# Three edits in a two-block transformer: mixes in halves and earlier exponentials, GpSimd passes in pieces, expert outputs weighted by VectorE

### Which function is being tuned?

```python
def swa_latent(q, k, v, k_ctx, v_ctx, sink):           # neighborhood_attention: same shape, with a bias instead of the sink
    ...
        s_loc = jnp.where(valid, s_loc, -jnp.inf)
        p = sink_softmax(jnp.concatenate([s_ctx, s_loc], axis=-1), sink).astype(v.dtype)
        return (jnp.einsum('bgrqc,bcgd->bqgrd', p[..., :n_ctx], v_ctx)
                + jnp.einsum('bgrqk,bkgd->bqgrd', p[..., n_ctx:], v_b))

def diff_attention(q, k, v, qc, kc, vc, lam, lam_init, g_sub, need_ctx):
    ...
        p = jax.nn.softmax(s, axis=-1)
        d = p[:, :, 0] - lam * p[:, :, 1]
        return jnp.einsum('bhqk,bkhv->bqhv', d.astype(vb.dtype), vb)

def ec_ffn(h, router_w, w_gate, w_up, w_down):
    ...
    hid = jax.nn.silu(jnp.einsum('becd,edf->becf', xg, w_gate)) * jnp.einsum('becd,edf->becf', xg, w_up)
    y = jnp.einsum('becf,efd->becd', hid, w_down) * top_aff[..., None].astype(h.dtype)
    return jax.vmap(lambda yb, ib: jnp.zeros((n_tok, d), yb.dtype).at[ib.reshape(-1)].add(yb.reshape(-1, d)))(y, idx)
```

### What was edited?

Where a call of `spread_attention` has three score buffers, the mix of a pair is cut into two halves, each placed behind the first group of transposes of one unit, and the exponentials run two units ahead instead of one, with three buffers for them; with two score buffers all stays as it was. In `diff_attention` the first head's queries are scaled by VectorE instead of GpSimd, GpSimd's long passes are cut into pieces, and VectorE's eight reciprocals of the gates become sixteen halves that stand before the combination instead of behind it. In `choice_experts` VectorE scales by affinity and gate in one pass, ScalarE's and GpSimd's passes go, and each set's scatter waits for that set alone.

```diff
+    PARTS = 2 if NBUF > 2 else 1
...
-        prob = [sb(f"prob{j}", [128, NBLK * 128]) for j in range(2)]
+        prob = [sb(f"prob{j}", [128, NBLK * 128]) for j in range(NBUF)]
...
-                def mix(pt):
...
                     bl = blocks(u)
-                    for j, b in enumerate(bl):
+                    cuts = [len(bl) * i // PARTS for i in range(PARTS + 1)]
+                    if half == 0:
+                        pe.wait_ge(taken_a, START + takes_a[first_group[u + 2]])
+                        pe.wait_ge(taken_v, START + takes_v[first_group[u + 2]])
+                        pe.wait_ge(outed, START + pt)
+                        p = work[u][0]
+                        if work[u][2] == 0 and (p == 0 or not v_once):
+                            pe.wait_ge(v_in[p], START + parts_in.get(v_in[p].num, 0))
+                    for j in range(cuts[half], cuts[half + 1]):
                         for a in range(2):
-                            mm = nc.tensor.matmul(mixed[a * DK:(a + 1) * DK, 0:128], v[0 if v_once else work[u][0] % 2][a][:, b, :],
+                            mm = nc.tensor.matmul(mixed[a * DK:(a + 1) * DK, 0:128], v[0 if v_once else work[u][0] % 2][a][:, bl[j], :],
                                                   probT[pt % 2][:, a * len(bl) + j, :], start=(j == 0), stop=(j == len(bl) - 1))
-                    mm.then_inc(mixed_s, 1)
+                    if half == PARTS - 1:
+                        mm.then_inc(mixed_s, 1)
 
                 for u in range(min(NBUF, U)):
                     for i in range(len(pieces(u))):
@@ -1151,9 +1156,10 @@
                             score(nxt, i)
                         if i < len(groups(u)):
                             turn(u, i)
-                        if i == 0 and u % 2 == 0 and u:
-                            mix(u // 2 - 1)
-                mix(PT - 1)
+                        if i == 0 and u >= 2 and u % 2 < PARTS:
+                            mix(u // 2 - 1, u % 2)
+                for half in range(PARTS):
+                    mix(PT - 1, half)
...
-                    if u >= 2:
-                        act.wait_ge(turned, START + first_group[u - 1])
+                    if u >= NBUF:
+                        act.wait_ge(turned, START + first_group[u - NBUF + 1])
...
-                exps(0)
+                for u in range(NBUF - 1):
+                    exps(u)
                 for u in range(U):
                     for g in range(len(groups(u))):
                         if by_act(u, g):
                             take(u, g)
-                    if u + 1 < U:
-                        exps(u + 1)
+                    if u + NBUF - 1 < U:
+                        exps(u + NBUF - 1)
...
-                    if u % 2 == 0 and u:
+                    if u >= 2 and u % 2 == PARTS - 1:
                         out(u // 2 - 1)
...
-                    po.wait_ge(y_ready, START + (e + 1) * YT)
-                    for s in range(NS):
-                        nc.gpsimd.tensor_tensor(y[e % B][s][:, :], y[e % B][s][:, :], gt[s][:, :], ALU.mult).then_inc(gated, 1)
                     if e:
                         po.wait_ge(summed, e * 16 * NS)
-                    po.wait_ge(gated, (e + 1) * NS)
                     for s in range(NS):
+                        po.wait_ge(y_ready, START + e * YT + (2 if s == 0 else YT))
                         po.indirect_dma_start(F, bass.IndirectOffsetOnAxis(ap=sets[s][4][0:sets[s][0], e:e + 1], axis=0), y[e % B][s][:, :], None,
                                               compute_op=ALU.add).then_inc(summed, 16)
...
                 for e in range(E):
-                    raise_gate(e, 0)
-                    if e:
-                        weigh(e - 1)
-                    for f in range(1, KF):
+                    for f in range(KF):
                         raise_gate(e, f)
-                weigh(E - 1)
...
+                def weigh(e):
+                    j = e % B
+                    if e == 0:
+                        ve.wait_ge(gt_in, 16 * NS)
+                    if e >= B:
+                        ve.wait_ge(summed, (e - B + 1) * 16 * NS)
+                    for n, (s, c) in enumerate(chunks):
+                        g = e * YC + n
+                        ve.wait_ge(downed, START + g + 1)
+                        cap, aff = sets[s][0], sets[s][5]
+                        for q in range(QT if c is None else 1):
+                            at_y, n_y = (q * (D // QT), D // QT) if c is None else (c * 512, 512)
+                            nc.vector.scalar_tensor_tensor(y[j][s][:, at_y:at_y + n_y], acc[g % 3][cap * q:cap * (q + 1), 0:n_y], aff[0:cap, e:e + 1],
+                                                           gt[s][:, at_y:at_y + n_y], ALU.mult, ALU.mult).then_inc(y_ready, 1)
+
                 modulate(0)
                 for e in range(E):
                     gate_up(e, 0)
+                    if e:
+                        weigh(e - 1)
                     gate_up(e, 1)
                     if e + 1 < E:
...
                     gate_up(e, 3)
+                weigh(E - 1)
...
                     po.wait_ge(q_in[h], START + 16)
-                    nc.gpsimd.tensor_scalar(q[h % 2][:, :], q[h % 2][:, :], A_DK ** -0.5, None, ALU.mult).then_inc(q_scaled, 1)
+                    for at in range(0, SEQ, SEQ // 4):
+                        part = q[h % 2][:, at:at + SEQ // 4]
+                        nc.gpsimd.tensor_scalar(part, part, A_DK ** -0.5, None, ALU.mult).then_inc(q_scaled, 1)
 
                 def norm(h):
                     po.wait_ge(scaled_up, START + h + 1)
                     po.wait_ge(outed, START + (h + 1) * tiles)
-                    y = YA[:, :, h * A_DV:(h + 1) * A_DV]
-                    nc.gpsimd.tensor_tensor(y, y, roots[:, h * tiles:(h + 1) * tiles].unsqueeze(2).broadcast_to([128, tiles, A_DV]), ALU.mult).then_inc(normed, 1)
-
-                scale(0)
+                    for t in range(0, tiles, 2):
+                        y = YA[:, t:t + 2, h * A_DV:(h + 1) * A_DV]
+                        r = roots[:, h * tiles + t:h * tiles + t + 2]
+                        nc.gpsimd.tensor_tensor(y, y, r.unsqueeze(2).broadcast_to([128, 2, A_DV]), ALU.mult).then_inc(normed, 1)
+
...
-                nc.gpsimd.tensor_scalar(rs[:, :, :], rs[:, :, :], 1.0, None, ALU.add).then_inc(gate_up, 1)
+                for t in range(tiles):
+                    nc.gpsimd.tensor_scalar(rs[:, t, :], rs[:, t, :], 1.0, None, ALU.add).then_inc(gate_up, 1)
...
-                po.wait_ge(gate_inv, START + tiles)
-                nc.gpsimd.tensor_tensor(RG[:, :, :], RG[:, :, :], rs[:, :, :], ALU.mult).then_inc(gate_made, 1)
-                po.wait_ge(gate_made, START + 1)
+                po.wait_ge(gate_inv, START + 2 * tiles)
+                for t in range(tiles):
+                    nc.gpsimd.tensor_tensor(RG[:, t, :], RG[:, t, :], rs[:, t, :], ALU.mult).then_inc(gate_made, 1)
                 po.wait_ge(gain_in, START + 16)
-                g4 = RG[:, :, :].rearrange("p t (h d) -> p (t h) d", d=G_DV)
-                nc.gpsimd.tensor_tensor(g4, g4, go[:, :].unsqueeze(1).broadcast_to([128, tiles * G_HEADS, G_DV]), ALU.mult).then_inc(gate_made, 1)
+                for t in range(tiles):
+                    po.wait_ge(gate_made, START + t + 1)
+                    g4 = RG[:, t, :].rearrange("p (h d) -> p h d", d=G_DV)
+                    nc.gpsimd.tensor_tensor(g4, g4, go[:, :].unsqueeze(1).broadcast_to([128, G_HEADS, G_DV]), ALU.mult).then_inc(gate_made, 1)
...
-                    pe.wait_ge(q_scaled, START + h + 1)
+                    if h == 0:
+                        pe.wait_ge(first_scaled, START + 1)
+                    else:
+                        pe.wait_ge(q_scaled, START + 4 * h)
...
+                ve.wait_ge(q_in[0], START + 16)
+                V_.tensor_scalar(q[0][:, :], q[0][:, :], A_DK ** -0.5, None, ALU.mult).then_inc(first_scaled, 1)
...
+                    if 4 <= u < 4 + 2 * tiles:
+                        t, c = divmod(u - 4, 2)
+                        ve.wait_ge(gate_up, START + t + 1)
+                        part = rs[:, t, c * GW // 2:(c + 1) * GW // 2]
+                        V_.reciprocal(part, part).then_inc(gate_inv, 1)
                     if u < U:
                         combine(u)
-                    if 4 <= u < 4 + 2 * tiles and u % 2 == 0:
-                        t = u // 2 - 2
-                        if t == 0:
-                            ve.wait_ge(gate_up, START + 1)
-                        V_.reciprocal(rs[:, t, :], rs[:, t, :]).then_inc(gate_inv, 1)
...
-        nc.gpsimd.tensor_tensor(bt[h % 2][:, :], bt[h % 2][:, :], mk[:, :], ALU.add).then_inc(added, 1)
-        po.wait_ge(added, h + 1)
+        for at in range(0, PATTERNS * BAND, BAND // 2):
+            part = slice(at, at + BAND // 2)
+            nc.gpsimd.tensor_tensor(bt[h % 2][:, part], bt[h % 2][:, part], mk[:, part], ALU.add).then_inc(added, 1)
```

(38 more changed lines are left out.)

### What does the profiler show before the change?

How to read it: one execution, slowest core, us unless ns; L and a number is a source line. 1 busy time by engine, 2 the same in 40 slices (tenths; PEclk the granted TensorE clock), 3 DMA queues, 4 the chain that set the end, 5 groups by cost and what they waited for, 6 DMA issues and landing times. The chain is left out here.

```text
span 4962.2 us, 59761 instructions
## 1 busy us (share of the span) xinstructions
PE 4250.6 (86%) x22943; PEld 2815.8 (57%) x22943; DVE 1981.2 (40%) x3727; ACT 1112.7 (22%) x2167; POOL 801.1 (16%) x811
## 2 busy tenths in 40 slices
PE   6997888968999798988869979997777494999996
PEld 4664555436887565556438867774555443444443
DVE  1224555144554223555254431204766714333332
ACT  1113344131111111334121111102543210011111
POOL 0110000302332111000202210004400101122221
PEclk8999999988999899999979989998998595999998
DMA  6114110368885414110189962104320013999997
GB/s 240 45 47 107 22 40 23 139 247 279 265 267 174 142 59 120 22 40 22 44 343 346 333 233 92 54 31 125 109 83 27 1 38 127 336 331 337 337 331 244
DMA packets 367328, 769.60 MB, mean 155 GB/s; under 512 B 60164, under 2 KB 136620, under 8 KB 365864
## 3 DMA queue, kind: packets, MB, share of 16 engines
q1 hardware_dynamic: 336936, 653.85, 37.9%
q0 software_dynamic: 24432, 90.30, 7.3%
q10 hardware_dynamic: 5712, 22.02, 1.1%
HBM read 650.60 MB, written 115.51 MB: 154 GB/s over the span
## 5 line engine op out<-in xcount | busy, mean ns | idle before, releaser
L3237 PE MATMUL bexp_gu<-bexp_wu,bexp_xT 128*128 128x512 f32 x1024 | 452.7, 595 | 7.6 <-DMA bexp_wu<-in_w_expert_up 4.5
L3237 PEld LDWEIGHTS bexp_gu<-bexp_wu,bexp_xT 128*128 128x128 f32 x1024 | 193.0, 191 | 239.0 <-issue 239.0
L3225 PE MATMUL bexp_acc<-bexp_wd,bexp_hid 128*128 128x512 f32 x512 | 225.1, 592 | 1.0 <-ACT bexp_hid L3179 1.0
L618 PE MATMUL p_ring<-p_hT,p_wc 128*128 128x256 f32 x1008 | 221.3, 382 | 5.1 <-DMA p_wc<-in_w_in 5.1
L618 PEld LDWEIGHTS p_ring<-p_hT,p_wc 128*128 128x128 f32 x1008 | 192.9, 192 | 32.1 <-issue 5.5
L626 PE MATMUL p_ring<-p_wt,p_hT 128*128 128x400 f32 (+2 forms) x480 | 170.8, 516 | 0.0
L2033 PE MATMUL l0exp_gu<-l0exp_xT,l0exp_wg 128*128 128x160 f32 x1024 | 156.0, 306 | 8.9 <-DVE l0exp_xT L2077 4.5
L3264 DVE TENSOR_SCALAR bexp_ex<-bexp_ex 128x512 f32<-128x512 f32 x32 | 15.8, 494 | 368.3 <-ACT bexp_ex L3191 368.3
L1108 PE MATMUL l0mla_scores<-l0mla_kT,l0mla_qT 96*128 96x512 f32 (+1 forms) x312 | 139.9, 536 | 21.2 <-DMA l0mla_qT<-RT 15.0
L3225 PEld LDWEIGHTS bexp_acc<-bexp_wd,bexp_hid 128*128 128x128 f32 x512 | 94.9, 190 | 108.9 <-issue 107.6
L2033 PEld LDWEIGHTS l0exp_gu<-l0exp_xT,l0exp_wg 128*128 128x128 f32 x1024 | 143.3, 192 | 19.0 <-issue 13.6
(11 more groups left out here) (665 smaller groups left out, 8281.5 us busy)
## 6 DMA issues: line engine op xcount, KB each, us to landing
bexp_wu<-in_w_expert_up SPq DMA_DIRECT2D x64, 2048.0 KB, 20.7
bexp_wd<-in_w_expert_down SPq DMA_DIRECT2D x32, 2048.0 KB, 7.9
l0exp_wg<-in_exp_w_gate SPq DMA_DIRECT2D x16, 2048.0 KB, 10.8
l0exp_wu<-in_exp_w_up SPq DMA_DIRECT2D x16, 2048.0 KB, 15.6
l0exp_wd<-in_exp_w_down SPq DMA_DIRECT2D x16, 2048.0 KB, 8.6
l1exp_wg<-in_exp_w_gate SPq DMA_DIRECT2D x16, 2048.0 KB, 9.2
l1exp_wu<-in_exp_w_up SPq DMA_DIRECT2D x16, 2048.0 KB, 14.2
l1exp_wd<-in_exp_w_down SPq DMA_DIRECT2D x16, 2048.0 KB, 10.9
```

The lines of the kernel that those rows point to most:

```text
L618: mm = nc.tensor.matmul(out[:, i * PC:(i + 1) * PC], wc[:, k, b * 128:(b + 1) * 128], hT[ch % 2][:, k, :], start=(k == 0), stop=(k == KD - 1))
L3225: mm = nc.tensor.matmul(acc[c][:, :], hid[j][:, f, :], wd[j][:, f, c * 512:(c + 1) * 512], start=(f == 0), stop=(f == KF - 1))
L3237: mm = nc.tensor.matmul(gu[h][:, :], xT[j][:, k, :], wu[j][h][:, k, :], start=(k == 0), stop=(k == KD - 1))
```

### How long did it take before?

| | |
|---|---|
| time, median of 3 runs (lowest to highest) | 4965.96 us (4955.68 to 4968.99) |
| the profiled execution: its time, its span | 4964.2 us, 4962.2 us |
| busy: PE, DVE, ACT, POOL | 4250.6 (86%), 1981.2 (40%), 1112.7 (22%), 801.1 (16%) |

### What did the forecast say?

TensorE was taken to bound the banded attentions and experts, VectorE's combination behind GpSimd the differential attention. Savings of 28 + 21 + 9 = 58 us from 4966 gave 4908 us, range 4885 to 4934.

### Faster or slower?

Faster: a run takes 1.6% less time than it did.

The kernel with the change takes 4881.43 us (median of 4 runs, 4879.8 to 4885.24) against 4965.36 us (4 runs, 4955.68 to 4968.99). The ratio is 0.9835, with a 95% interval from 0.9818 to 0.9852; by the medians it is 84 us less.

The account below looks back on a forecast made before the run.

Parts of the forecast that it names:

- the sum's terms: Savings over the whole kernel: 28 us in banded and neighbourhood attentions, 21 in differential attention, 9 in the experts, 58 together.
- Banded attention: TensorE's waits for copy and exponential go: 0.5 us on some 48 full-width pairs, 24 us; 6 narrow pairs perhaps 3.
- Half mixes: In the banded attentions, the half mix fills TensorE's 0.25 us wait per pair for ScalarE's copy of the first transposed group.
- Neighbourhood attention: Mostly the wait for the copy shows there: 16 pairs at 0.25 us, 4 us saved.
- Differential attention: VectorE's combinations stand 20 us behind GpSimd's addition; in pieces each stands for one piece only, 14 us back.
- Reciprocals: In differential attention, 14.0 us of gate reciprocals move into the 33.2 us wait for exponentials; about half was exposed, 6 us.
- the first scaling: At the differential attention's start, scaling on VectorE saves 1 to 2 us of its 2.80.
- only the ends count: In the experts TensorE is the limit, so savings come at the layers' ends: some 6 us in the first, 3 in the second.
- The way to the other side: Added VectorE passes delay gating about 2 us per 32 experts, split mixes gain nothing: near 5000 us; chance of slower 0.02.

### Why the prediction named the right places and too small a gain

The measured outcome is 84 us (4965.36 to 4881.43 us, ratio 0.9835, 0.9818 to 0.9852), and its main cause is that TensorE no longer stands for late exponentials in the banded attentions: with the exponentials two units ahead and nothing else changed the kernel took 4940.6 us beside 4968.45 (ratio 0.9937, 0.9914 to 0.9960), and the two banded stages fell by 22.3 and 11.6 us, 34 of the 42 us that they lose with the whole change. The second cause is that VectorE's combination in the differential attention no longer stands behind GpSimd: with GpSimd's passes in pieces alone the kernel took 4950.28 us (ratio 0.9963, 0.9953 to 0.9974) and that stage 268.5 us instead of 287.9; TensorE's wait for the combination fell from 17.1 to 1.6 us.

The step that failed is the size of the sum's terms, above all of the first: for the banded and neighbourhood attentions the forecast had 28 us and the stages gave 41.6. The mechanisms that it named all showed, save one: it put GpSimd's effect on the inside of the experts at nothing.

- **Banded attention: the gap was priced from the wrong pair.** The forecast took one steady pair of the second layer, saw 0.25 us of waiting for a copy and 0.29 us for an exponential, multiplied by some 48 pairs, and put 3 us on the 6 narrow context pairs of the first layer: 28 us with the neighbourhood form. For the steady pair the number was right, 5.87 us became 5.32, but by luck: with the halves alone such a pair saved 0.20 us and with the earlier exponentials alone 0.42, so one edit was priced too high and the other too low. For the other pairs the number failed too. The timeline of the kernel before, at the first layer's narrow context units, TensorE:

```profile
754.03 0.70 PE L1108 MATMUL l0swa_scores<-l0band_k,l0swa_qT 128*128 128x256 f32 x2 [0.78 <-ACT l0swa_prob L1178]
...
758.58 0.70 PE L1108 MATMUL l0swa_scores<-l0band_k,l0swa_qT 128*128 128x256 f32 x2 [0.78 <-ACT l0swa_prob L1178]
```

  There TensorE stands 0.78 us for an exponential, not 0.29; that this is so because a unit with few matmuls leaves less work to hide an exponential behind is argued and not tested. The intervals between one pair's output and the next, over the ten pairs of one head pair: the five narrow and outer ones took 4.89, 4.69, 4.08, 4.76 and 6.83 us, with the earlier exponentials 4.51, 3.99, 3.02, 3.50 and 5.80, with the whole change 4.84, 3.82, 2.82, 3.46 and 5.08. That is 4.4 and 5.2 us saved on five pairs, about 1 us each, where the steady ones save 0.42 and 0.55. The list of TensorE's waits for each whole stage would have come nearer: 14.7 + 8.7 us for exponentials and copies in the first layer, 9.3 + 7.0 in the second, 39.7 us together, and 41.8 came back. That nearness is partly luck as well, for the same two errors cancel in it. A stop of TensorE costs more than its listed idle: the earlier exponentials alone removed 22.7 us of listed waits and gave 33.9 (some 2 us of it the clock's), on a steady pair 0.42 for 0.29, for TensorE's busy time fell with them, from 142.7 to 133.8 us and from 123.0 to 119.6, with the same matmuls. And the halves cost more than the forecast allowed, as the next point tells.
- **Half mixes: right on the wait, wrong on their own cost, and the smaller part.** The forecast had them fill the wait for the copy, and allowed 3 us in all for the added start of a mix per pair (24 + 3 + 4 made 28). With the halves alone that wait vanished from the trace (8.7 us in the first layer), but the stages fell by only 6.0 and 3.3 us, and the kernel by a ratio of 0.9985 (0.9970 to 1.0001). A mix in two costs 0.88 + 0.66 us where one took 1.31, so about 0.23 us per pair is paid for it, some 12 us on the 54 pairs of the two banded stages; TensorE's busy time there rose by 4.9 and 6.8 us with the halves alone.
- **Neighbourhood attention: at most half of the forecast 4 us.** A pair fell from 7.01 to 6.88 us there, which is 2 us on 16 pairs; in the stage that is not to be seen, since it took 128.4 to 134.9 us in five kernels that left its code alone, and 128.6 after. The two halves cost 0.88 + 1.09 us where one mix took 1.75, 0.22 more, which eats much of what closing the 0.25 us gap gives.
- **Differential attention: the mechanism was right, the credit too small.** The forecast saw 20 us of combinations standing behind GpSimd and booked 14, expecting each to stand for a piece. Of the combinations' standing, what stays is 2.7 us (52.3 us of combinations, 32 times 1.55 is 49.6). And the profile that the forecast read was a short one: in five kernels with this stage as before, the stage took 287.9 to 297.2 us and the standing 19.8 to 31.6 us, and the stage less the standing was 265.6 to 268.1 in each. With pieces alone it was 268.5 - 2.7 = 265.8. So the standing counts nearly in full. Part of what came back may be TensorE's clock: the mean granted in the stage rose from 0.91 to 0.95 of 2.4 GHz with the pieces alone; how much it gave is open. In the first layer's experts VectorE's addition is held in a like way: 640 ns with GpSimd's gate passes, 242 without. The Trainium skill, "SBUF — State Buffer", section "Who interferes with whom", says that VectorE and GpSimd share a pair of ports, that the second to start is blocked until the first ends, and that a VectorE instruction with two inputs in SBUF is blocked by a GpSimd instruction that reads SBUF but not by one that only writes. The trace of the kernel before agrees in both: 8.16 us beside a 6.92 us addition, and beside an 8.17 us memset, which only writes, the plain 1.55 (the addition in the experts reads one tensor, so the rule on two inputs does not cover it):

```profile
3413.48 8.17 POOL L2466 MEMSET da_rep<- 64x9652 f32 x1
3413.75 1.55 DVE L2423 SCALAR_TENSOR_TENSOR da_prob<-da_prob,da_weight 128x1280 f32<-128x1280 f32 x1
```

- **Reciprocals and the first scaling.** The forecast had half of the 14.0 us of reciprocals exposed, 6 us back. Moved alone, they took the stage from 287.9 to 276.7 us; on top of the pieces, 268.5 became 261.0. So 7.5 to 11 us: VectorE's wait for the exponentials (33.2 us) had room for all of them and shrank by 14.5 with the whole change, and TensorE's wait for VectorE's copies, which had stood behind the whole reciprocals, fell from 28.8 to 21.8 us with the reciprocals moved alone. The first scaling takes 0.69 us on VectorE (2.80 on GpSimd), and the first score then waits for the keys' transfer; the stretch before it fell by 2.2 us (forecast 1 to 2), from 443.6 to 441.4, where kernels that leave it alone took 442.6 to 443.9.
- **Experts: "only the ends count" was wrong for the first layer.** The ends gave 7.7 us there (forecast 6) and 2.3 in the second layer (forecast 3), and the stage's beginning took 2.2 and 0.9 us longer. In the second layer nothing else changed: the stretch from the first to the last down product is 335.0 us before and after. But in the first layer, where GpSimd passed twice per expert, it fell too, from 434.9 to 427.0 us, although TensorE was busy for 427.9 of the 434.9. With ScalarE's scaling kept and only the gate moved from GpSimd to VectorE, this inner stretch was 426.9, so it is GpSimd's pass that cost it. Which of VectorE's delayed instructions TensorE then waited for, the trace does not name: it lists 14 waits before the gate's matmuls as issue, 4.4 us together and up to 0.5 us each, and none of them with the gate moved.
- **The way to the other side did not come.** The forecast's strongest rival was that VectorE's new passes would hold up the gating by 2 us per expert, and the split mixes gain nothing. With the experts' change alone the kernel took 4955.29 us beside 4968.45 (ratio 0.9964, 0.9948 to 0.9981), and TensorE's busy share inside rose (424.4 of 427.0 us).
- **The range failed because the errors did not cancel.** All three places were priced too low: 28 us for 41.6, of which 39.7 stood in the list of waits; 21 for 29.1, with 20 us of standing booked as 14; 9 for 14.9, with the inside of the first layer's experts at nothing. Their errors added to 27 us, where the range allowed 23.

### What carries over to other kernels?

Price a wait from the list of waits over the whole stage and check it on a steady unit, not the other way round: here narrow and outer units waited longer than the steady one. Expect that a stop can cost more than its listed idle (here 33.9 us came back for 22.7 listed, some 2 of them by the clock), and that a group of matmuls cut in two can cost more than the whole. Where a GpSimd pass runs beside VectorE instructions with two operands in SBUF, look for one of them whose duration is far above its shortest; cutting the GpSimd pass into pieces gives that time back even though the pass itself becomes longer, here 30.1 to 37.9 us for the four additions. A stage whose busiest engine is at 98% may still be slowed by another engine's pass: the first layer's experts lost 8 us of 434.9 to GpSimd.

### What did the runs show of the hardware that was not expected?

- The same stage with the same code took 287.9, 291.8, 291.1, 291.6 and 297.2 us in five kernels that differ elsewhere, in step with how long VectorE stood behind GpSimd (19.8, 25.3, 24.4, 25.5, 31.6 us). With GpSimd in pieces the standing was 2.7 and 2.8 us in both kernels that have them.
- Ending one group of mixes and starting another costs TensorE about 0.23 us by the trace's durations: 0.88 + 0.66 us for 12 and 8 matmuls, 1.31 for 20.
- A GpSimd addition of 128x3200 took 6.92 us at its shortest in one piece; a tenth of it took 0.86 us, so ten take 8.6, about 0.2 us for each further piece. The hold goes both ways: of the 40 pieces after, 36 took 0.85 to 0.87 us and 4 took 2.10 to 2.12, and each of these 4 began while a combination was running.
